# First two chunks of the key/value projection: x ahead of the weights, and one pass over the key weights for both chunks

**Profile.** The page is one execution under the profiler, slowest core; times in us unless marked ns, Lnnn a source line. Parts: engine busy times, 40 slices in busy tenths (PEclk is TensorE's granted clock), DMA queues, the critical chain, the costliest instruction groups (busy, mean ns, idle before and its releaser), DMA issues.

```text
span 3502.2 us, 61145 instructions; the slowest of 8 cores (3487.3 to 3502.2 us)
## 1 busy us (share of the span) xinstructions
PE 3258.8 (93%) x23280; PEld 1992.2 (57%) x23280; DVE 1584.4 (45%) x3209; ACT 724.4 (21%) x1241; POOL 382.7 (11%) x552
## 2 busy tenths in 40 slices
PE   4799998888888888999999999999799999999997
PEld 1344444445555555666666666666466666666666
DVE  4556663766666662333333333334633333333337
ACT  1132231023434344321010010013520010010113
POOL 1000000022222212000100000001000100001010
PEclk8899998999999999999999999999899999999998
DMA  9378997433333325444543444444233544444542
GB/s 216 106 176 183 202 197 168 88 70 70 70 70 70 71 64 136 89 73 66 84 74 62 84 73 64 84 71 72 40 67 64 88 73 67 85 73 74 100 80 98
DMA packets 140861, 329.35 MB, mean 94 GB/s; under 512 B 47356, under 2 KB 68764, under 8 KB 131104
## 3 DMA queue, kind: packets, MB, share of 16 engines
q0 software_dynamic: 64224, 226.52, 38.2%
q1 hardware_dynamic: 76352, 98.92, 9.5%
HBM read 505.42 MB, written 33.88 MB: 154 GB/s over the span
## 4 chain that ended last, share of the span: by engine, by line
PE 85%; DVE 6%; DMA 4%; issue 3%; ACT 1%; DVEq 0%; another core or an unknown queue 0%; SPq 0%; POOL 0%; ACTq 0%; POOLq 0%
PE ps L747 55%; PE ps L435 6%; PE ps L428 5%; PE ps L621 4%; PE ps L605 2%; PE ps L672 2%; PE ps L638 2%; PE ps L639 2%; DVE big L1366 2%; DMA big<-cache_k,idxP 1%; DMA kt_scr<-big 1%; PE ps L818 1%; PE ps L480 1%; PE ps L844 1%; PE ps L413 1%
## 5 line engine op out<-in xcount | busy, mean ns | idle before, releaser
L747 PE MATMUL ps<-big 128*128 128x354 bf16 (+2 forms) x12912 | 1921.0, 312 | 8.9 <-ACT big L1145 5.8
L747 PEld LDWEIGHTS ps<-big 128*128 128x128 bf16 x12912 | 1255.7, 97 | 673.8 <-issue 9.8
L1086 ACT ACTIVATE big<-big 128x354 f32<-128x354 f32 (+2 forms) x264 | 130.1, 493 | 1563.0 <-DVE big L1612 1145.6
L1580 DVE TENSOR_TENSOR big<-ps,big 128x354 f32<-128x354 f32 (+2 forms) x384 | 200.7, 523 | 431.2 <-PE ps L747 431.2
L1366 DVE TENSOR_REDUCE big<-ps 128x2 f32<-128x512 f32 (+1 forms) x424 | 275.5, 669 | 164.0 <-PE ps L605 124.9
L1612 DVE TENSOR_TENSOR big<-ps,big 128x354 f32<-128x354 f32 (+2 forms) x264 | 137.6, 521 | 451.6 <-PE ps L747 426.6
L428 PE MATMUL ps<-big 128*128 128x512 bf16 x1024 | 241.9, 392 | 79.4 <-DVE big L1176 59.4
L1615 DVE TENSOR_TENSOR big<-ps,big 128x354 f32<-128x354 f32 (+2 forms) x264 | 137.6, 521 | 350.9 <-PE ps L747 350.9
L1036 ACT ACTIVATE big<-ps 128x512 bf16<-128x512 f32 (+5 forms) x400 | 223.4, 565 | 309.9 <-PE ps L639 232.3
L621 PE MATMUL ps<-big 128*128 128x512 bf16 (+1 forms) x1152 | 253.5, 319 | 30.0 <-DVE big L1394 16.6
L435 PE MATMUL ps<-big 128*128 128x512 bf16 x1024 | 230.7, 381 | 0.0
(11 more groups left out here) (272 smaller groups left out, 2238.1 us busy)
## 6 DMA issues: line engine op xcount, KB each, us to landing
big<-w_gate POOLq DMA_DIRECT2D x88, 512.0 KB, 5.2
big<-w_up POOLq DMA_DIRECT2D x88, 512.0 KB, 5.2
big<-w_down POOLq DMA_DIRECT2D x128, 352.0 KB, 4.7
big<-x_pc SPq DMA_DIRECT2D x32, 1024.0 KB
big<-w_cv POOLq DMA_DIRECT2D x24, 512.0 KB, 6.0
big<-x_res SPq DMA_DIRECT2D x16, 531.0 KB, 11.6
kt_scr<-big SPq DMA_DIRECT2D x64, 128.0 KB
v_scr<-big SPq DMA_DIRECT2D x64, 128.0 KB
```

The lines of the kernel that those rows point to most:

```text
L747: ins = PE.matmul(PS[b][:, 0:n], wt[:, ch, :], rhs(ch)[:, c0:c0 + n], start=(ch == 0), stop=(ch == nch - 1))
L1580: V.tensor_tensor(to, PS[banks[t]][:, 0:nn], to, ALU.add).then_inc(*res_v.up(*event, oc, t))
```

**Old kernel.**

- time, median of 3: 3529.79 us
- profiled execution, its own time: 3503.53 us
- its span, slowest core: 3502.2 us
- spans of the 8 cores: 3487.3 to 3502.2 us
- PE busy: 3258.8 us (93%)
- DVE, ACT busy: 1584.4 us (45%), 724.4 us (21%)
- chain that ended last: PE 85%, DVE 6%, DMA 4%, issue 3%
- PE waiting in the first 145 us: 55.7 us for L1176, 20.0 us for the first key weight

**Reference program.**

```python
def rmsnorm(x, g):
    y = xf * lax.rsqrt(jnp.mean(xf * xf, axis=-1, keepdims=True) + RMS_EPS)
    return (y * g).astype(x.dtype)
...
h = rmsnorm(x, norm_mix[0])            # d_model 2048, 4096 tokens seen by each core
q, k, v, gate_b, gate_c, x_conv = split(h @ w_in)
k = rope(k.reshape(B, T, 8, 128), pos) # 8 heads of 128
v = v.reshape(B, T, 8, 128)
# attention over the cached pages and k, v; conv; @ w_o; SwiGLU; pooling layer; SwiGLU; norm
```

**Change tried.** TensorE's order takes key tile i of chunk 0 and of chunk 1 one after the other. The square sums of both chunks, rows and columns, are taken ahead of the first key tile. VectorE prepares all 8 pieces of both chunks and both tables before it takes out a key tile. The weights are issued once piece 5 of x has landed instead of piece 1, and pieces 8 to 10 of x are issued after key stores 7, 11 and 15.

```diff
-    SEQ = [("k", c, i) for c in range(2) for i in range(8)]
+    SEQ = [("k", c, i) for i in range(8) for c in range(2)]
...
+        for c in range(2):
+            square_rows(c)
+            square_columns(c)
         for n, (kind, c, i) in enumerate(SEQ):
...
+        def key_out(c, i):
+            j = KEYS.index((c, i))
+            ...
+            if j > 0:
+                V.wait_ge(*kst_v.at(*KEYS[j - 1]))
+            V.tensor_tensor(T1[:, :], ps[:, :], CSR[c % 2][:, 0, :], ALU.mult)
+            ...
+            if c < 6:
+                if j >= 2:
+                    V.wait_ge(*k_out[j % 2].at(j - 2))
+                to = KST[j % 2]
...
         for p in range(4):
             prep(p)
-        for c in range(NCK):
+        scaled_tables(0)
+        for p in range(4, 8):
+            prep(p)
+        scaled_tables(1)
+        for j in range(16):
+            key_out(*KEYS[j])
+        for p in range(8, 12):
+            prep(p)
+        for c in range(2, NCK):
+            scaled_tables(c)
             for i in range(8):
...
-        G.wait_ge(*x_ld[1].at(1))
+        G.wait_ge(*x_ld[2].at(5))
...
         cs_load(0)
-        for p in range(3, 7):
+        for p in range(3, 8):
             x_load(p)
         cs_load(1)
...
-        for c in range(2):
-            for i in range(8):
-                key_store(c, i)
-                if c == 0 and i % 2:
-                    x_load(7 + i // 2)
+        for j in range(16):
+            key_store(*KEYS[j])
+            if j in (7, 11, 15):
+                x_load(8 + (7, 11, 15).index(j))
```

More of the change, by code:

```diff
@@ L391, in build_program @@
     POS = {tile_: n for n, tile_ in enumerate(SEQ)}
+    KEYS = [tile_[1:] for tile_ in SEQ if tile_[0] == "k"]
     VALUES = [tile_[1:] for tile_ in SEQ if tile_[0] == "v"]
@@ L417, in tensor_program, with square_rows, square_columns @@
         PE.wait_ge(*const_v.at("all"))
+        def square_rows(c):
+            PE.wait_ge(*sqd_v.at(c))
+            if c > 0:
+                PE.wait_ge(*lc_s.at(c - 1))
+            PE.matmul(PS[6][:, :], onesf[:, :], SQA[:, 0:512], start=True, stop=True).then_inc(*nmb.up(c))
+        def square_columns(c):
+            PE.wait_ge(*ln_s.at(c))
+            for tt in range(4):
+                ins = PE.matmul(PS[6][:, tt:tt + 1], SQA[:, tt * 128:(tt + 1) * 128], onesf[:, 0:1], start=True, stop=True)
+            ins.then_inc(*nmc.up(c))
+        for c in range(2):
+            square_rows(c)
+            square_columns(c)
         for n, (kind, c, i) in enumerate(SEQ):
@@ L436, in tensor_program @@
                 ins.then_inc(*vmm.up(c, i))
[L437 to L446, removed]
+            if c >= 2 and (kind, i) == ("v", 0):
+                square_rows(c)
+            if c >= 2 and (kind, i) == ("k", 1):
+                square_columns(c)
             if kind == "v" and c >= 2:
@@ L1203, in page_out, with scaled_tables @@
                             ALU.mult).then_inc(*kms_v.up(t))
-        for p in range(4):
-            prep(p)
-        for c in range(NCK):
+        def scaled_tables(c):
             V.wait_ge(*rs_s.at(c))
@@ L1214, in vector_program @@
             V.wait_ge(*rt_v.at(c))
-            for i in range(8):
[L1216 to L1238, removed]
-                    prep((c + 1) * 4 + i // 2)
[L1240 to L1245, removed]
@@ new lines, in key_out @@
+        def key_out(c, i):
+            j = KEYS.index((c, i))
+            ps = PS[bank_of(POS["k", c, i])]
+            V.wait_ge(*kmm.at(c, i))
+            if j > 0:
+                V.wait_ge(*kst_v.at(*KEYS[j - 1]))
+            V.tensor_tensor(T1[:, :], ps[:, :], CSR[c % 2][:, 0, :], ALU.mult)
+            V.tensor_tensor(T2[0:64, :], ps[64:128, :], CSR[c % 2][64:128, 1, :], ALU.mult)
+            V.tensor_tensor(T2[64:128, :], ps[0:64, :], CSR[c % 2][0:64, 1, :], ALU.mult).then_inc(*ke_v.up(c, i))
+            V.wait_ge(*ke_v.at(c, i))
+            if c < 6:
+                if j >= 2:
+                    V.wait_ge(*k_out[j % 2].at(j - 2))
+                to = KST[j % 2]
+            else:
+                if j >= 50:
+                    V.wait_ge(*ko_out[j % 2].at(j - 2))
+                    V.wait_ge(*kc_s.at(j - 2))
+                to = OKF[j % 2]
+            for b in range(2):
+                ins = V.scalar_tensor_tensor(to[:, b * 256:(b + 1) * 256], T1[:, b * 256:(b + 1) * 256], 1.0, T2[:, b * 256:(b + 1) * 256],
+                                             ALU.mult, ALU.add, accum_out=ksum[:, i, 2 * c + b:2 * c + b + 1])
+            ins.then_inc(*kst_v.up(c, i))
@@ new lines, in vector_program @@
+        for p in range(4):
+            prep(p)
[6 more added lines that the diff above has]
+        for p in range(8, 12):
+            prep(p)
+        for c in range(2, NCK):
+            scaled_tables(c)
+            for i in range(8):
+                key_out(c, i)
+                if i % 2 and c < 7:
+                    prep((c + 1) * 4 + i // 2)
+                for t in PLACE.get((c, i), ()):
+                    page_out(t)
@@ L1890, in key_store @@
         def key_store(c, i):
-            j = c * 8 + i
+            j = KEYS.index((c, i))
             if c < 6:
@@ L1907, in value_store @@
                 Y.dma_start(out=v_own[r0:r0 + 128, half * 512:(half + 1) * 512], in_=OVF[j % 2][:, :]).then_inc(*vo_out[j % 2].up(j))
-        for c in range(2):
-            for i in range(8):
-                key_store(c, i)
-                if c == 0 and i % 2:
-                    x_load(7 + i // 2)
-                if c == 1 and i == 2:
-                    cs_load(2)
+        for j in range(16):
+            key_store(*KEYS[j])
+            if j in (7, 11, 15):
+                x_load(8 + (7, 11, 15).index(j))
+            if j == 5:
+                cs_load(2)
         late_loads()
```

**Estimate beforehand.** TensorE was taken to bound the kernel over most of its span, but not at the start. Key tiles from 69 us, 55.3 + 3.5 us, plus 1 to 2 us stores, end near 129 us; 3529.8 - 15 = about 3515 us, range 3503 to 3528.

**Outcome.** New time over old: 0.9964, so close to no change.

The kernel after takes 3520.78 us (median of 12 executions), the one before 3536.94 us beside it; the ratio is 0.9964, with a 95% interval of 0.9952 to 0.9976. That is 12.7 us faster, between 8.5 and 17 us. (Some executions of either kernel were disturbed; the medians hold them, the ratio does not.)

A forecast was written before the change was run, and what follows sets the result against it.

The forecast's parts named there:

- The main cause: VectorE, key tiles of chunks 0 and 1: two store buffers held up chunk 1's preparation; removing it was forecast to end key tiles 15 us earlier.
- TensorE starts late, at about 69 us: Start of key tiles: preparation and second square sums of chunk 1 come first, so first key tile at about 69, not 20 us.
- The last piece of chunk 1: Piece 7 of x: goes out near 47 us; chunk 1's preparation ends at 65 us if it lands by 59 us.
- the sum over partitions: Before chunk 1's preparation: TensorE's row sum, counted with ScalarE's root and the tables at about 5 us together.
- the first matmuls lose 3.5 us to the lower clock: Start of key tiles on TensorE: first twenty matmuls at the lower clock add 3.5 us to 55.3 us for sixteen tiles.
- The forecast's own row: Profile row cited for the lower clock at the first key tile: 7.40 us for twenty matmuls.
- weights and pages fill the queues only till 105 us: DMA queues during key tiles: after piece 5 lands near 37 us, weights and pages fill them till about 105 us.
- the six PSUM banks hide the slow stores but for 1 to 2 us: Key tiles: six banks cover the slow first stores almost wholly; 1 to 2 us charged, key tiles end near 129 us.
- the forecast 25 us: Key tile stores: the first stores still take some 25 us, from 76 us on.
- the lead at the first value tile reaches the end: Values and everything behind: they hang on key tiles by waits, not the clock, so the 15 us reach the end.

**Why the prediction was right on the gain, and where its sum missed.**

All starts of tiles here are means of the eight cores, where no core is named. The first value tile is the mark: all 16 key tiles of the first two chunks are done when it starts.

**The main cause.** Before, VectorE could not write a third key tile while two slow stores were out, and the scaling of pieces of x for chunk 1 stood behind those tiles in VectorE's program. TensorE stood 47.0 us for these pieces, and about 20 us of that came from the two store buffers. The change takes the scaling out from behind the stores; that is what made the kernel 12.7 us faster. It is shown from two sides. Moving only that work ahead, with the tile order and the weights as before, took the kernel to 0.9932 of its time (0.9894 to 0.9970), and the first value tile from 146.4 us to 125.7 us. Leaving all order alone and giving the key tiles six store buffers instead of two took it to 0.9936 (0.9916 to 0.9955), with the first value tile at 123.0 us, and TensorE's wait for chunk 1's pieces to 26.9 us. The headline part of the change, x first and the weights behind it, carries none of the gain that could be measured: with the weights put back behind piece 1 in the changed kernel, and all else of the change kept, the first value tile came at 133.1 us, against 134.0 and 134.4 us in two traces of the changed kernel.

**That TensorE starts late, at about 69 us, and that this is the price.** Right: the first key tile starts at 69.6 to 71.2 us in the eight cores, against 20.0 to 22.3 us before. The last piece of chunk 1, sent out behind the first weights at 47.5 us, landed at 59.3 us on the slowest core, just as VectorE came to it. The one term that was a little short is the sum over partitions: 1.02 us before, behind a running TensorE, 2.05 us after, where TensorE had stood since the first tables.

**That the first matmuls lose 3.5 us to the lower clock.** Right in kind, about 1 us too much. The changed kernel with six store buffers has no other loss in this stretch, and it takes 57.7 us from the first key tile to the first value tile, against 55.25 us at 3.45 us a tile: 2.5 us. The forecast's own row gives 3.1 us (7.40 us for twenty matmuls, against 4.3 us at 3.45 us for sixteen). In the first trace of the changed kernel the first ten key tiles took 37.8 us on the slowest core, 3.3 us over ten at 3.45 us. That looks like the forecast, but only 1.7 us of it lie in the first tile (5.18 us); about 1.5 us come from a granted clock of 0.81 to 0.99 between 80 and 95 us, which the second trace does not have on any core. The Trainium skill says in "TensorE: Matmul & The Clock Gate", Part 1, that an idle array runs at 1.2 GHz and that activity releases the throttle, with 426.7 ns from one 512-column matmul to the next in that state and 215.7 ns at 2.4 GHz; the traces agree (3.45 us for sixteen in a run, 216 ns each; 7.40 us for twenty behind a wait, 370 ns each, which lies between the two as the clock rose on the way).

**That weights and pages fill the queues only till 105 us, so that the six PSUM banks hide the slow stores but for 1 to 2 us.** This is the step that missed. On the slowest core the DMA engines are still full at 108 to 111 us (a share of 1.01). Not only the first two stores were slow: they took 17.6 and 23.1 us, a little less than the forecast 25 us, but the third, out at 97.8 us, took 15.4 us and the fourth 7.3 us. VectorE waited for a store three times (11.6, 6.1 and 4.4 us), and TensorE then stood 4.3 us on the slowest core, and ran again at the lower clock behind that. From the first key tile to the first value tile the changed kernel took 63.4 us in one trace and 63.2 us in the other, against 57.7 us when only six store buffers were added to it: the stores cost 5.5 to 5.7 us, not 1 to 2 us. With the six buffers the first value tile came at 129.1 us, just what had been forecast for the change itself. The reason is where the weights went. They start 25 us later than before, and while only x is loaded (12 to 37 us) the DMA engines run at a share of 0.56 instead of 1.02 as with the weights early: some 11 us of transfer are put off, and the engines stay full till 111 us instead of 98 us. With the weights put back behind piece 1 in the changed kernel, and its two store buffers kept, TensorE ran through the key tiles in 57.4 us. The Trainium skill, "DMA: Bandwidth & Descriptors", Queues, rings and completion order, says that each DMA engine goes round-robin between the rings it has work for, a packet at a time. The traces fit it: a store of 128 KB is not held until all weights are through. In the changed kernel the first one landed at 96.9 us and the last weight at 100.8 us; in the kernel before with six store buffers the first two landed at 69.8 and 82.4 us and the last weight at 85.8 us.

**That the lead at the first value tile reaches the end.** Borne out within the interval: the lead there is 9.9 us by the first pair of traces and 12.0 us by a second (11.0 us without two cores of the kernel before that had a lower clock in the key tiles), and the time fell by 12.7 us (8.5 to 17). It could not be read from the spans of the first two traces, which differ by 25 us the other way: from 200 to 500 us core 4 ran at a granted clock of 0.94 in the changed kernel and at 1.00 in the old one. When both were run again on another occasion, two cores of the old kernel had the 0.94, and the changed kernel kept 1.00. One doubt stays open. In the comparison that gave the 12.7 us the slowest core of the changed kernel was nearly always one of cores 4 to 7, with a mean granted clock of about 0.97 against 0.98 on cores 0 to 3; whether the kernel before had the same there is not known, so part of the lead may have gone to the clock.

**The total.** 15 us were forecast, 12.7 us measured. The cause, the late start and the carry-over were right, the lower clock a little too dear; the store stall was 1 to 2 us in the sum and 5.5 to 5.7 us on the chip. At the first value tile the forecast was 129 us and the chip gave 134.0 and 134.4 us, so the lead there was 3 to 5 us short of the 15. That the time came within 2.3 us of the forecast owes something to luck: the interval of 8.5 to 17 us is too wide to tell the two sums apart.

**What to carry to other kernels.**

Where an engine that feeds the main one also drains it through a small ring of store buffers, look at what stands behind the drain in its program: a wait for a store then delays the feed. Try first the smallest cure, more buffers from memory that a later stage owns, or the feed moved ahead of the drain; the first gave 22 us here and the second 24 us, and neither needs the weights put off. And when a bulk transfer is put off, add up where its time goes: 25 us at a DMA share of 0.56 kept the engines full till 111 us instead of 98 us, and made the stores late. To judge a change in one stage, time a mark just behind that stage on all cores, and look at the granted clock of each core before two traces are compared.

**What the runs showed of the hardware that was not expected.**

One core's granted clock over the same 300 us of dense matmuls was 1.00 in one execution and 0.94 in another of the same program, with nothing in the program to tell them apart: core 2 of the kernel before went from its first value tile to its last key tile in 428 us and in 452 us. The 0.94 is a mean: in that execution the core was granted 0.81 from 120 to 280 us, and 1.00 from 320 to 500 us. A comparison of single traces can be off by more than the change; the stage that was changed, timed by the start of a tile in the mean of all cores, moved by 0.4 us between the two traces of the changed kernel and by 2.5 us between the two of the kernel before.

A load of 1 MB of x took 37.4 us (out at 54.6 us, there at 92 us) in the kernel before with six store buffers, with the weights coming in and two key stores ahead of it on its queue, which took 21.6 and 31.1 us themselves. It took 20.9 us in the kernel before with only the preparation moved ahead, with the weights but no store ahead of it, and 5.1 to 5.5 us on the slowest core of the changed kernel between 20 and 42 us, before weights were under way. How much of the 37.4 us the stores made was not separated.

In the changed kernel TensorE waits once more in the value tiles, 2.4, 1.3 and 2.3 us on cores 1 to 3. Fifteen small loads for later stages go out between the last key store and the first value store, and on core 1 ScalarE waits 21.5 us for that store. Moving them was not tried, nor were six buffers together with the preparation moved ahead.

```profile
150.18 0.33 SPq L1897 DMA_DIRECT2D eall<-c_eall  x1
...
159.16 6.89 SPq L1924 DMA_DIRECT2D v_scr<-big  x5
...
162.43 1.26 ACT L946 ACTIVATE big<-ps,rcol 128x512 bf16<-128x512 f32 x2 [21.48 <-DMA v_scr<-big]
163.26 2.97 PE L451 MATMUL ps<-big 128*128 128x512 bf16 x13 [2.38 <-ACT big L946]
```

That is the timeline of core 1 of the kernel after: start, length, engine, line, what, idle time before it and its releaser.
